# Weight units stored as two blocks of 128 rows of 4096 bytes, in an eight-core hybrid trunk layer

## The chip, the cores and the metric

The kernel runs on the 8 cores of one Trainium2 chip. Each core computes 64 of the 512 positions; the cores exchange nothing. The metric is the device time of the slowest core in microseconds, as the median over runs.

## The reference

One layer on x of 512 x 2048, float32, batch 1:

```
c_act = silu(c);  mod = c_act @ ada_w + ada_b          # 2048 x 12288; six vectors sh1 sc1 gt1 sh2 sc2 gt2
h = rms_norm(x, g) * (1 + sc1) + sh1
z = h @ w_in + b_in                                    # 2048 x 9216: x_rnn, g_rnn, x_pool, g_br
ya = rg_lru(causal_dwconv(x_rnn)) * gelu(g_rnn)        # eight heads, 256 x 256 gates each
yb = multiscale_pool(x_pool)                           # windows 2, 4, 8, 16, then 256 x 256 maps
merged = sig(g_a) * (ya @ proj_a) + sig(g_b) * (yb @ proj_b)
x = x + gt1 * (merged @ w_out)
h = rms_norm(x, g2) * (1 + sc2) + sh2
up = causal_dwconv(h @ w_up)                           # 2048 x 11264
x = x + gt2 * ((silu(u_act) * u_lin) @ w_down)         # 5632 x 2048
return rms_norm(x, final_g)
```

All weights are float32, and every core needs all of them.

## The kernel before

Each core reads the whole set of weights once, some 360 MB, for its own 64 positions, and a window of the sequence for the recurrence. The weights are cut into units. A unit is one SBUF slot of 128 partitions x 2048 float32 (UNIT, 8192 bytes in each partition, 1 MB in all); the eight `w_lru` units ("g") are half as wide. In device memory a unit is a block of its own, 128 rows of 8192 bytes one after the other, so one load moves 128 rows of 8192 contiguous bytes to 128 partitions. The host lays them out so (`blocks`, and the list `shared` in `kernel`).

`stream` gives the order of all units: first the 96 units of `ada_w` (modulation), with those of the recurrent branch (`w_x`, `w_lru`) between them; then the chunks of `chunks`: `gr` (gelu branch), `xp` (pool input), then `gb`, `ga`, `pb`, `pa` (gates and projections) four times, `wo`, and for 11 groups of the feed-forward part `ua`, `ul`, `dn`. `slots` assigns each unit a slot of `raw` (11 slots, 9 of them from the chunks on) and finds the unit that held the slot before.

SP issues every load of weights, in the order of the stream: `load` (L498) waits until the unit before in the same slot is used up (L501, the semaphore that `used` names), and then issues one DMA (L503). The very last unit (`dn`) is loaded in two halves of its columns (`halves`, L447), each with rows of 4096 bytes, so that its first matmuls can start earlier. A few other loads stand in SP's queue among them (L505 to L526: parameters, x, the gate bias `gate_bias` whose rows of 16 tiles are loaded four tiles at a time, x_own), and two output stores at the end (L529).

When a unit has landed, ScalarE makes its rounded high part (`high`, L840), VectorE the low part (`weight_low`, L1138), and TensorE three matmuls of parts (L568 to L570, or L574 to L576). The units of `ada_w` are multiplied on VectorE (`mac_row`, L1152) or TensorE (L593), and those of `dn` by TensorE from the slot as it is (L717). TensorE signals `unit_done`, on which SP waits for the slot. `split_of` (L437) and `halves` take a unit's width from the last dimension of its tensor in memory.

Of the kernel before, what the change touches and what calls it, by code (L numbers as in the profile page):

```python
# [22 lines left out]
P = 128  # L23
SEQ, D, D_FF = 512, 2048, 5632
HEADS, TAPS, FFN_TAPS = 8, 4, 3
# [13 lines left out]
NQ = NT // QT  # L39
GROUPS = FT // QT  # L40
HC = D // HEADS
UNIT = QT * MC
# [3 lines left out]
AQ = NT // AT  # L46
HALF = AC // P


SLOTS = 13  # L50
LATE_HI = 9
G_SLOT = LATE_HI + 1
# [33 lines left out]
BLOCKS = [m * 2 + q for q in range(2) for m in (SC1, SH1)]  # L86
# [65 lines left out]
def slots():  # L152

    units = stream()
    late_from = units.index(units_of(chunks()[1])[0])
    heads_from = units.index(("ada", EARLY, 0))
    raw, hi, loads, last = {}, {}, [0] * SLOTS, {}  # L160
    turns = {"ada": 0, "x": 0, "late": 0, "hi": 0}

    def pick(ring, name):
        turns[name] += 1
        return ring[(turns[name] - 1) % len(ring)]

    for u, key in enumerate(units):
        late = u >= late_from
        if u == late_from:
            turns["late"], turns["hi"] = turns["ada"] % len(ADA_SLOTS), 0  # L170
        if key[0] == "g":
            slot = G_SLOT
        elif late:
            slot = pick(range(LATE_HI), "late")
        elif key[0] == "ada":
            slot = pick(ADA_SLOTS if u >= heads_from else ADA_SLOTS + (G_SLOT,), "ada")
        else:
            slot = pick(X_SLOTS, "x")
        loads[slot] += 1
        raw[key] = slot, loads[slot], last.get(slot)  # L180
        if key[0] == "g":
            hi[key] = slot, last.get(slot)
        last[slot] = key
        if key[0] not in ("ada", "g", "dn"):
            slot = pick(LATE_HI_ORDER if late else EARLY_HI, "hi")
            hi[key] = slot, last.get(slot)
            last[slot] = key
    return raw, hi
# [16 lines left out]
def build(nc):  # L205
    def dram(name, shape, kind="ExternalInput"):
        return nc.dram_tensor(name, shape, F32, kind=kind).ap()
# [5 lines left out]
    consts = dram("consts", [P, NCONST])  # L213
    gate_bias = dram("gate_bias", [EXT, NT, 2 * P])
    w_of = {
        "ada": dram("ada_w", [len(BLOCKS), AQ, P, UNIT]),
        "x": dram("w_x", [HEADS, 2, P, UNIT]),
        "g": dram("w_lru", [HEADS, 1, P, UNIT // 2]),
        "gr": dram("w_gr", [NQ, 4, P, UNIT]),
        "xp": dram("w_xp", [NQ // 2, 4, P, UNIT]),  # L220
        "pw": dram("w_pool", [1, 1, P, UNIT]),
        "ga": dram("w_ga", [NQ, 4, P, UNIT]),
        "gb": dram("w_gb", [NQ, 4, P, UNIT]),
        "pa": dram("w_pa", [NQ, 4, P, UNIT]),
        "pb": dram("w_pb", [NQ, 2, P, UNIT]),
        "wo": dram("w_wo", [NQ, 4, P, UNIT]),
        "ua": dram("w_ua", [GROUPS, 4, P, UNIT]),
        "ul": dram("w_ul", [GROUPS, 4, P, UNIT]),
        "dn": dram("w_dn", [GROUPS, 4, P, UNIT]),
    }  # L230
    out_t = dram("out_t", [P, NT, OWN], "ExternalOutput")

# [2 lines left out]
    raw_at, hi_at = slots()  # L235
    w_keys = [key for key in units if key[0] != "ada"]
# [10 lines left out]
    with ctx:  # L247
# [7 lines left out]
        def at(name, shape, dt, offset):  # L255
            size = 4 * int(np.prod(shape[1:]))
            top[0] = max(top[0], offset + size)
            return nc.alloc_sbuf_tensor_at(name, shape, dt, offset=base + offset), offset + -(-size // 32) * 32


        raw, _ = at("raw", [P, LATE_HI + 2, UNIT], F32, 0)
        w_lo, _ = at("w_lo", [P, LATE_HI + 2, UNIT], F32R, 0)
        w_hi, o = at("w_hi", [P, SLOTS - LATE_HI, UNIT], F32R, 4 * UNIT * LATE_HI)

# [32 lines left out]
        xp, t = at("xp", [P, PT, POOLED], F32, after_rows)  # L297
# [128 lines left out]
        def used(key):  # L426

            name, a, b = key
            if name == "ada":
                return (pe_summed, pe_units.index((a, b)) + 1) if on_pe(a, b) else (mac, macs_before(a, b + 1))  # L430
            return unit_done, w_at[key] + 1

        def loaded(key, j=0):

            return (last_half_in, 16) if j else (raw_in[raw_at[key][0]], 16 * raw_at[key][1])

        def split_of(key):  # L437

            slot, n = raw_at[key][0], w_of[key[0]].shape[3]
            hi = w_hi[:, hi_at[key][0] - LATE_HI]  # L440
            return raw[:, slot, 0:n], hi[:, UNIT - n:] if key[0] == "g" else hi, w_lo[:, slot, 0:n]

# [3 lines left out]

        def halves(key):  # L447

            n, parts = w_of[key[0]].shape[3], 2 if key == w_keys[-1] else 1
            return [slice(j * n // parts, (j + 1) * n // parts) for j in range(parts)]  # L450

        def chunk_end(chunk):
# [43 lines left out]
        @block.sync  # L496
        def _(sp):
            def load(key):  # L498
                slot, _, before = raw_at[key]
                if before:  # L500
                    sp.wait_ge(*used(before))  # L501
                for j, half in enumerate(halves(key)):
                    sp.dma_start(raw[:, slot, half], w_of[key[0]][key[1], key[2], :, half]).then_inc(loaded(key, j)[0], 16)  # L503

            sp.dma_start(par[:], params).then_inc(params_in, 16)  # L505
            for q in range(NQ):
                qs = slice(q * QT, (q + 1) * QT)
                load(units[q])
                sp.dma_start(xT[:, qs], x_t[q]).then_inc(x_in[q], 16)
            sp.dma_start(const[:], consts).then_inc(consts_in, 16)  # L510
            for key in units[NQ:]:
                load(key)
                if key == ("gr", 2, 0):

                    sp.wait_ge(unit_done, w_at[("x", HEADS - 1, 1)] + 1)
                if key in (("gr", 3, 0), ("gr", 3, 2), ("gb", 0, 1), ("gb", 0, 3)):
                    n = (("gr", 3, 0), ("gr", 3, 2), ("gb", 0, 1), ("gb", 0, 3)).index(key)
                    sp.dma_start(gate_b_in[:, 4 * n:4 * n + 4], gate_bias[:, 4 * n:4 * n + 4]).then_inc(bias_in[n], 16)
                if key == ("gb", 0, 0):

                    sp.wait_ge(rec_kept, HEADS)
                    sp.dma_start(par_ffn[:], params_ffn).then_inc(ffn_in, 16)
                if key == ("gb", 1, 0):

                    sp.wait_ge(pooled_lo_made, len(WINDOWS))
                    sp.dma_start(x_own[:], x_own_t).then_inc(x_own_in, 16)  # L526
            for n in range(0, NQ, 2):
                sp.wait_ge(out_made, n + 1)
                sp.dma_start(out_t[:, n * QT:(n + 1) * QT], out_sb[:, n * QT:(n + 1) * QT]).then_inc(out_done, 16)  # L529
            sp.wait_ge(out_done, 16 * NQ)  # L530
# [27 lines left out]
        def _(pe):  # L558
# [3 lines left out]
            def parts(key, k, width, m0, m1):  # L562

                _, hi, lo = split_of(key)
                return hi[:, k * width + m0:k * width + m1], lo[:, k * width + m0:k * width + m1]
# [138 lines left out]
            def down(g, n):  # L704
                key = ("dn", g, n)
                pe.wait_ge(*loaded(key))
                pe.wait_ge(uf_made, g + 1)
                if g == 0 and n == 0:

                    pe.wait_ge(var2, 1)  # L710
                    pe.wait_ge(mod_ready, len(BLOCKS))
                for t in range(QT):
                    if t and t % (QT // len(halves(key))) == 0:
                        pe.wait_ge(*loaded(key, 1))

                    half = slice(t % 2 * OWN, (t % 2 + 1) * OWN)
                    mm = pe.matmul(ps[half, DOWN_BANK + n], uf[:, g % 2, t], down_weights(key, t),  # L717
                                   start=g == 0 and t < 2, stop=g == GROUPS - 1 and t >= QT - 2)
                mm.then_inc(unit_done, 1)
# [112 lines left out]
        def _(act):  # L832
            def high(key):
                if key[0] == "dn":
                    return
                full, hi, _ = split_of(key)
                act.wait_ge(*loaded(key))
                if hi_at[key][1]:
                    act.wait_ge(*used(hi_at[key][1]))
                act.activation(hi, full, ACT.Copy).then_inc(hi_made, 1)  # L840
# [276 lines left out]
        def _(v):  # L1117
# [15 lines left out]
            def weight_low(key):  # L1133
                if key[0] == "dn":
                    return
                full, hi, lo = split_of(key)
                v.wait_ge(hi_made, split_at[key] + 1)
                v.tensor_tensor(lo, full, hi.bitcast(F32), ALU.subtract).then_inc(lo_made, 1)  # L1138
# [410 lines left out]
    return np.ascontiguousarray(w).reshape(n // width, k // (tiles * P), P, tiles * width)  # L1549


# [63 lines left out]
```

## Time and profile before

| | us |
|---|---|
| timed runs, median (lowest, highest) | 1121.34 (1117.04 to 1139.36), 3 runs |
| profiled execution, span of its slowest core | 1127.6 |
| spans of the 8 cores in that execution | 1121.6 to 1127.6 |
| busy: PE, PEld, DVE, ACT | 979.2, 571.0, 809.7, 597.9 |
| DMA queue of the loads, share of 16 engines | 97.1% |

The profiled execution is told by its span alone, from the first to the last instruction; no time around it is listed. It lies 6.3 us above the median of the timed runs. Engines: PE is TensorE's matmuls, PEld its weight loads, DVE VectorE, ACT ScalarE, SP the engine that issues the loads. The DMA share is the mean busy share of the core's 16 DMA engines. A packet is one contiguous piece that a DMA engine moves; the smallest ones are semaphore writes.

### The profile page before, as it was taken

How to read it: one execution, taken by the hardware profiler on the slowest of the kernel's cores; microseconds unless marked ns; L12 is line 12 of the kernel's file. 1: busy time of each engine (PE TensorE's matmuls, PEld its weight loads, DVE VectorE, ACT ScalarE, POOL GpSimd, SP SyncE). 2: the span in 40 equal slices, each digit the busy share in tenths (PEclk: the TensorE clock that was granted, in tenths of full speed). 3: DMA queues.
4: the chain of work that ended last, by engine and by line, in shares of the span. 5: the costliest groups of instructions: out<-in, count | busy, mean ns of one | idle time of the engine just before them, and what ended most of it. 6: DMA issues, size and time to landing. Idle time of an engine off the chain costs nothing.

```text
span 1127.6 us, 11058 instructions; the slowest of 8 cores (1121.6 to 1127.6 us)
## 1 busy us (share of the span) xinstructions
PE 979.2 (87%) x4312; PEld 571.0 (51%) x4312; DVE 809.7 (72%) x848; ACT 597.9 (53%) x542; POOL 3.8 (0%) x15
## 2 busy tenths in 40 slices
PE   4649689999999677999999989999898889888987
PEld 1106367777777344565555545554354335444553
DVE  2456388898898858987888877796667566656673
ACT  2132345656556658866666666674445433544452
POOL 0000000000000000000000000000000000000000
PEclk9758699999999898989999999999998889888989
DMA  9999999999999979999999999999999999999994
GB/s 287 334 337 336 334 336 284 338 333 339 336 333 330 333 259 331 331 331 334 339 340 337 337 339 336 339 338 331 337 347 333 336 343 338 336 339 342 330 336 174
DMA packets 53280, 369.38 MB, mean 328 GB/s; under 512 B 5836, under 2 KB 7788, under 8 KB 9196
## 3 DMA queue, kind: packets, MB, share of 16 engines
q1 hardware_dynamic: 52940, 368.41, 97.1%
q8 instruction: 34, 0.56, 0.2%
q10 hardware_dynamic: 288, 0.26, 0.1%
q14 instruction: 18, 0.15, 0.0%
HBM read 368.12 MB, written 0.52 MB: 327 GB/s over the span
## 4 chain that ended last, share of the span: by engine, by line
DMA 26%; PE 21%; DVE 8%; ACT 5%; issue 2%; DVEq 0%; ACTq 0%
DMA raw<-w_ua 15%; PE ps L568 7%; PE ps L570 6%; PE ps L569 6%; DVE w_lo L1138 6%; ACT w_hi L840 4%; DMA raw<-w_gb 4%; DMA raw<-w_wo 2%; DMA raw<-w_ga 2%; DMA raw<-w_pa 2%; DMA raw<-w_dn 2%; PE ps L717 1%; PE ps L733 0%; ACT L960 0%; PE ps L736 0%
## 5 line engine op out<-in xcount | busy, mean ns | idle before, releaser
L1138 DVE TENSOR_TENSOR w_lo<-raw,w_hi 128x2048 fp32r<-128x2048 f32 (+1 forms) x209 | 467.9, 2248 | 133.8 <-ACT w_hi L840 133.2
L840 ACT ACTIVATE w_hi<-raw 128x2048 fp32r<-128x2048 f32 (+1 forms) x209 | 391.7, 1881 | 254.9 <-DMA raw<-w_ua 92.7
L569 PE MATMUL ps<-w_hi,h_hi 128*67 128x512 f32 (+2 forms) x704 | 286.6, 407 | 0.0
L570 PE MATMUL ps<-w_lo,h_hi 128*67 128x512 f32 (+2 forms) x704 | 286.5, 407 | 0.0
L568 PE MATMUL ps<-w_hi,h_hi 128*67 128x512 f32 (+1 forms) x480 | 199.1, 415 | 52.9 <-DVE w_lo L1138 52.5
L1152 DVE SCALAR_TENSOR_TENSOR acc<-raw,cact,acc 128x1024 f32<-128x1024 f32 x92 | 118.0, 1283 | 63.8 <-DMA raw<-ada_w 62.1
L570 PEld LDWEIGHTS ps<-w_lo,h_hi 128*67 128x67 f32 (+2 forms) x704 | 100.8, 143 | 70.4 <-issue 9.2
L569 PEld LDWEIGHTS ps<-w_hi,h_hi 128*67 128x67 f32 (+2 forms) x704 | 101.4, 144 | 61.7 <-issue 7.3
L568 PEld LDWEIGHTS ps<-w_hi,h_hi 128*67 128x67 f32 (+1 forms) x480 | 68.8, 143 | 115.6 <-DVE w_lo L1138 72.9
L568 PE MATMUL ps<-w_hi,h_lo 128*66 128x512 f32 (+1 forms) x224 | 92.6, 413 | 24.0 <-DVE w_lo L1138 24.0
L574 PE MATMUL ps<-h_hi,w_lo 128*128 128x512 f32 x256 | 104.4, 408 | 7.9 <-DVE h_lo L1131 4.8
L575 PE MATMUL ps<-h_hi,w_hi 128*128 128x512 f32 x256 | 101.4, 396 | 0.0
L576 PE MATMUL ps<-h_lo,w_hi 128*128 128x512 f32 x256 | 101.3, 396 | 0.0
L593 PE MATMUL ps<-raw,cact 128*32 128x512 f32 x352 | 54.7, 708 | 31.6 <-DMA raw<-ada_w 27.4
L717 PE MATMUL ps<-raw,uf 128*64 128x512 f32 x352 | 80.8, 599 | 0.7 <-DMA raw<-w_dn 0.7
L574 PEld LDWEIGHTS ps<-h_hi,w_lo 128*128 128x128 f32 x256 | 49.1, 192 | 32.7 <-issue 12.6
L568 PEld LDWEIGHTS ps<-w_hi,h_lo 128*66 128x66 f32 (+1 forms) x224 | 32.1, 143 | 52.3 <-DVE w_lo L1138 30.7
L576 PEld LDWEIGHTS ps<-h_lo,w_hi 128*128 128x128 f32 x256 | 49.0, 192 | 10.8
L575 PEld LDWEIGHTS ps<-h_hi,w_hi 128*128 128x128 f32 x256 | 49.2, 192 | 9.6
L846 ACT ACTIVATE sums<-ps 128x512 f32<-128x512 f32 x12 | 7.1, 593 | 84.5 <-PE ps L601 84.5
L717 PEld LDWEIGHTS ps<-raw,uf 128*64 128x64 f32 x352 | 23.1, 136 | 44.0 <-issue 39.9
L593 PEld LDWEIGHTS ps<-raw,cact 128*32 128x32 f32 x352 | 8.0, 116 | 57.4 <-DMA raw<-ada_w 39.5
(166 smaller groups left out, 775.9 us busy)
## 6 DMA issues: line engine op xcount, KB each, us to landing
raw<-ada_w SPq DMA_DIRECT2D x96, 1024.0 KB, 19.6
raw<-w_ua SPq DMA_DIRECT2D x44, 1024.0 KB, 19.7
raw<-w_ul SPq DMA_DIRECT2D x44, 1024.0 KB, 21.2
raw<-w_dn SPq DMA_DIRECT2D x43, 1024.0 KB, 18.8
raw<-w_x SPq DMA_DIRECT2D x16, 1024.0 KB, 18.2
raw<-w_gr SPq DMA_DIRECT2D x16, 1024.0 KB, 13.5
raw<-w_gb SPq DMA_DIRECT2D x16, 1024.0 KB, 19.8
raw<-w_ga SPq DMA_DIRECT2D x16, 1024.0 KB, 20.1
```

The costliest lines, as they stand in the source:

```text
L568: pe.matmul(out, a_lo, b_hi, start=start, stop=False)
L569: pe.matmul(out, a_hi, b_hi, start=False, stop=False)
L570: return pe.matmul(out, a_hi, b_lo, start=False, stop=stop)
L574: pe.matmul(out, w_l, b_hi, start=start, stop=False)
L575: pe.matmul(out, w_h, b_hi, start=False, stop=False)
L576: return pe.matmul(out, w_h, b_lo, start=False, stop=stop)
L593: mm = pe.matmul(ps[j * TILE:(j + 1) * TILE, ada_bank(i)], small["cact"][:, t:t + 1].broadcast_to([P, TILE]), w[:, j * MC:(j + 1) * MC], s ...
L717: mm = pe.matmul(ps[half, DOWN_BANK + n], uf[:, g % 2, t], down_weights(key, t), start=g == 0 and t < 2, stop=g == GROUPS - 1 and t >= QT - 2)
L840: act.activation(hi, full, ACT.Copy).then_inc(hi_made, 1)
L846: act.activation(sums[:], ps[:, ada_bank(i)], ACT.Copy).then_inc(sums_kept, 1)
L1138: v.tensor_tensor(lo, full, hi.bitcast(F32), ALU.subtract).then_inc(lo_made, 1)
L1152: v.scalar_tensor_tensor(s, w, c, s, ALU.mult, ALU.add).then_inc(mac, 1)
```

## The change

Every weight tensor in memory gets one more dimension, RUNS = 2, ahead of the partitions: a unit is now two blocks of 128 rows of 4096 bytes (2048 for `w_lru`), the first with the left half of every row and the second with the right half. The row of a slot is put together from two runs that lie 512 KB apart (256 KB for `w_lru`). The load is still one DMA; only the last unit, which was loaded in two halves before, takes one block with each. The contents of the slots in SBUF, the order, the waits and all compute are unchanged.

```diff
+RUNS = 2
...
-        "ada": dram("ada_w", [len(BLOCKS), AQ, P, UNIT]),
-        "x": dram("w_x", [HEADS, 2, P, UNIT]),
-        "g": dram("w_lru", [HEADS, 1, P, UNIT // 2]),
+        "ada": dram("ada_w", [len(BLOCKS), AQ, RUNS, P, UNIT // RUNS]),
+        "x": dram("w_x", [HEADS, 2, RUNS, P, UNIT // RUNS]),
+        "g": dram("w_lru", [HEADS, 1, RUNS, P, UNIT // 2 // RUNS]),
...
-            slot, n = raw_at[key][0], w_of[key[0]].shape[3]
+            slot, n = raw_at[key][0], RUNS * w_of[key[0]].shape[4]
...
-            n, parts = w_of[key[0]].shape[3], 2 if key == w_keys[-1] else 1
+            n, parts = RUNS * w_of[key[0]].shape[4], 2 if key == w_keys[-1] else 1
...
-                for j, half in enumerate(halves(key)):
-                    sp.dma_start(raw[:, slot, half], w_of[key[0]][key[1], key[2], :, half]).then_inc(loaded(key, j)[0], 16)
+                w, cuts = w_of[key[0]][key[1], key[2]], halves(key)
+                for j, half in enumerate(cuts):
+                    if len(cuts) == RUNS:
+                        sp.dma_start(raw[:, slot, half], w[j]).then_inc(loaded(key, j)[0], 16)
+                    else:
+                        sp.dma_start(raw[:, slot, half].rearrange("p (r n) -> p r n", r=RUNS), w.rearrange("r p n -> p r n")
+                                     ).then_inc(loaded(key, j)[0], 16)
...
+def in_runs(w):
+
+    *outer, p, n = w.shape
+    return np.ascontiguousarray(w.reshape(*outer, p, RUNS, n // RUNS).swapaxes(-2, -3))
...
+    shared = {name: in_runs(w) if name.startswith("w_") or name == "ada_w" else w for name, w in shared.items()}
```

The other tensors of `w_of` change in the same way.

## Rows read from the trace of the kernel before

**Rows 1.** The page: busy times, 40 slices, the queue of the loads.
```profile
span 1127.6 us, 11058 instructions; the slowest of 8 cores (1121.6 to 1127.6 us)
...
PE 979.2 (87%) x4312; PEld 571.0 (51%) x4312; DVE 809.7 (72%) x848; ACT 597.9 (53%) x542; POOL 3.8 (0%) x15
...
DMA  9999999999999979999999999999999999999994
GB/s 287 334 337 336 334 336 284 338 333 339 336 333 330 333 259 331 331 331 334 339 340 337 337 339 336 339 338 331 337 347 333 336 343 338 336 339 342 330 336 174
DMA packets 53280, 369.38 MB, mean 328 GB/s; under 512 B 5836, under 2 KB 7788, under 8 KB 9196
...
q1 hardware_dynamic: 52940, 368.41, 97.1%
```

**Rows 2.** Busy time of each engine by stretch: start:end, length, engines, clock, DMA.
```profile
20.00:120.00 100.00, 69.49 (x299) 32.47 (x298) 47.21 (x51) 22.51 (x33) 0.00 (x0) 0.76 1.00 336
395.00:425.00 30.00, 22.04 (x102) 12.40 (x100) 16.07 (x12) 17.18 (x18) 0.00 (x0) 0.90 0.79 261
560.00:1090.00 530.00, 472.31 (x2034) 253.49 (x2033) 379.75 (x396) 283.71 (x190) 0.00 (x0) 0.95 1.00 338
1111.00:1127.60 16.60, 11.34 (x64) 6.33 (x60) 5.84 (x22) 3.70 (x8) 2.45 (x4) 0.93 0.15 55
```

**Rows 3.** The chain that ended last, one group of the feed-forward part: start, length, what.
```profile
901.98 20.04 DMA raw<-w_ua
922.04 1.92 ACT w_hi L840
923.99 2.30 DVE w_lo L1138
926.33 0.69 PE ps L568
```

**Rows 4.** What SP waited for: us in total, times, longest.
```profile
SPq L503 <- PE ps L570: 558.2, 181, 12.2
SPq L503 <- PE ps L576: 135.6, 15, 12.2
SPq L503 <- PE ps L593: 130.5, 29, 18.2
...
SPq L503 <- DVE acc L1152: 61.6, 22, 11.0
SPq L503 <- PE ps L717: 55.8, 36, 1.9
```

**Rows 5.** Loads by tensor: count, KB each, median us from issue to landing.
```profile
raw<-w_ua SPq DMA_DIRECT2D x44, 1024.0 KB, 19.7
```

**Rows 6.** DMA from 560 to 1090 us, then from 20 to 120 us.
```profile
DMA packets 24555, 178.96 MB, mean 338 GB/s; under 512 B 2727, under 2 KB 2727, under 8 KB 2727
...
q1 hardware_dynamic: 24531, 178.63, 99.4%
...
q1 hardware_dynamic: 4724, 33.51, 99.6%
```

**Rows 7.** DMA from 204 to 212 us, then from 137 to 142 us.
```profile
DMA packets 432, 2.65 MB, mean 331 GB/s; under 512 B 47, under 2 KB 47, under 8 KB 171
...
q1 hardware_dynamic: 432, 2.65, 99.3%
...
DMA packets 284, 1.62 MB, mean 324 GB/s; under 512 B 31, under 2 KB 31, under 8 KB 143
...
q1 hardware_dynamic: 282, 1.60, 93.9%
```

**Rows 8.** DMA from 1109 to 1111 us, then from 1100 to 1111 us.
```profile
DMA packets 123, 0.55 MB, mean 274 GB/s; under 512 B 17, under 2 KB 17, under 8 KB 95
...
q1 hardware_dynamic: 123, 0.55, 66.3%
...
DMA packets 623, 3.80 MB, mean 346 GB/s; under 512 B 72, under 2 KB 72, under 8 KB 246
...
q1 hardware_dynamic: 623, 3.80, 92.5%
```

**Rows 9.** DMA from 484 to 490 us, where the gate bias passes.
```profile
DMA packets 434, 2.00 MB, mean 333 GB/s; under 512 B 35, under 2 KB 212, under 8 KB 212
...
q1 hardware_dynamic: 434, 2.00, 104.2%
```

**Rows 10.** Issues on SP, ns min/median/max: w_lru, then gate_bias.
```profile
L503 SPq DMA_DIRECT2D raw<-w_lru x8: 328/328/328, 128.6 to 371.2; - x8
...
L518 SPq DMA_DIRECT2D lo_f<-gate_bias x4: 405/430/661, 450.4 to 473.9; - x4
```

More of the change, by code:

```diff
@@ L215, in build @@
     w_of = {
-        "ada": dram("ada_w", [len(BLOCKS), AQ, P, UNIT]),
-        "x": dram("w_x", [HEADS, 2, P, UNIT]),
-        "g": dram("w_lru", [HEADS, 1, P, UNIT // 2]),
[L219 to L229, printed above, removed]
+        "ada": dram("ada_w", [len(BLOCKS), AQ, RUNS, P, UNIT // RUNS]),
+        "x": dram("w_x", [HEADS, 2, RUNS, P, UNIT // RUNS]),
+        "g": dram("w_lru", [HEADS, 1, RUNS, P, UNIT // 2 // RUNS]),
+        "gr": dram("w_gr", [NQ, 4, RUNS, P, UNIT // RUNS]),
+        "xp": dram("w_xp", [NQ // 2, 4, RUNS, P, UNIT // RUNS]),
+        "pw": dram("w_pool", [1, 1, RUNS, P, UNIT // RUNS]),
+        "ga": dram("w_ga", [NQ, 4, RUNS, P, UNIT // RUNS]),
+        "gb": dram("w_gb", [NQ, 4, RUNS, P, UNIT // RUNS]),
+        "pa": dram("w_pa", [NQ, 4, RUNS, P, UNIT // RUNS]),
+        "pb": dram("w_pb", [NQ, 2, RUNS, P, UNIT // RUNS]),
+        "wo": dram("w_wo", [NQ, 4, RUNS, P, UNIT // RUNS]),
+        "ua": dram("w_ua", [GROUPS, 4, RUNS, P, UNIT // RUNS]),
+        "ul": dram("w_ul", [GROUPS, 4, RUNS, P, UNIT // RUNS]),
+        "dn": dram("w_dn", [GROUPS, 4, RUNS, P, UNIT // RUNS]),
     }
```

## The prediction

> **What bounds the kernel now.** I read the head of the page first [rows 1]. The row to look at is not PE's 87% but the DMA row: the core's 16 DMA engines are busy for nine tenths or more in 38 of 40 slices, and the bytes per slice are nearly flat, 330 to 347 GB/s from slice 16 to the last but one. The queue of the weight loads (q1) alone keeps the engines busy 97.1% of the span. The stretches [rows 2] say it more sharply. From 560 to 1090 us the DMA share is 1.00 at 338 GB/s while PE is busy 472.3 of 530 us (89%), DVE 72%, ACT 54%. In the first stage, where PE is busy 69.5 of 100 us, the rate is 336 GB/s. Very different compute, the same rate: transfers set the pace, and compute follows. The chain of waits [rows 3] agrees: it passes again and again through a weight load and its high-part copy. SP, which issues all loads, mostly waits for a free slot [rows 4], and a 1 MB load takes some 19.7 us from issue to landing [rows 5]. At 338 GB/s 1.049 MB take 3.1 us, so six loads are queued at any time and no engine starves. The one real hole is at 395 to 425 us (share 0.79), where slots come free late; the last 16.6 us hold almost no transfers. Neither is touched.
>
> So the time is, nearly, bytes times engine time per byte. The bytes stay the same. The question is only what a byte costs in runs of 4096 bytes instead of 8192.
>
> **What a row costs now.** From 560 to 1090 us q1 had 24,531 packets in 99.4% of 16 engines [rows 6]: 0.994 x 16 x 530 = 8429 us of engine time. 2727 of the packets are under 512 bytes (the semaphore writes behind each load), and the other 21,804 are rows of 8192 bytes (21,804 x 8192 = 178.6 MB, the row's figure). That is 386.6 ns for a row with its share of semaphore writes, 47.19 us of engine time per MB. From 20 to 120 us it is 0.996 x 1600 / 33.51 = 47.6 us per MB.
>
> **The change part by part.** *More packets.* 340 of the weight loads are of 1 MB: 340 x 128 = 43,520 rows, each now two packets of 4096 bytes; eight `w_lru` loads have rows of 4096, now two of 2048 (1024 packets more). The page's 53,280 packets become about 97,800. The bytes, loads, semaphores, slots and waits are the same, and so are the SBUF layout and all compute. One nanosecond more per row is 43,520 / 16 = 2.72 us on the engines' path.
>
> *The price of 4096-byte packets.* The kernel already has some: those of `w_lru`, whose rows lie densely at a pitch of 4096 bytes exactly as in one of the new blocks, and the two halves of the last unit. From 204 to 212 us [rows 7] q1 held 0.993 x 16 x 8 = 127.1 us; 261 packets are of 8192 bytes and 171 - 47 = 124 of 4096. The former take 261 x 386.6 = 100.9 us, which leaves 26.2 us, 211 ns each. From 137 to 142 us it is 75.1 us, 139 and 112 packets, 53.7 and 21.4 us: 191 ns. Together 47.6 us for 236, 202 ns. Two of them make 382 to 422 ns, about 403, against 386.6. With 2.72 us per ns the bounds of this term are -12 us, +96 us, and +45 us at the pooled value. The subtraction is rough: one per cent more for the rows of 8192 in the same windows moves the pooled price by 7 ns.
>
> A bound below comes from the last two microseconds of loading [rows 8], when the queue runs out: 0.663 x 32 = 21.2 us for 0.55 MB, 38.6 us per MB, 78 of 106 data packets being of 4096 bytes. So an engine with light load moves such a packet in about 158 ns, 316 per row. The engines could carry 18% more than they do now, with short packets too. Something behind them caps the rate, and the flat 336 to 338 GB/s over stages is how a cap looks. This is the choice of the forecast: a cost that belongs to the engine (a few ns per packet) comes out of time in which it now waits for data. The 202 ns do not contradict this. When one load of short rows stands among long ones, a slower engine gives its share away; when all are alike there is nobody to give it to. I take 0 ns for the full units, and +1 us for what is not absorbed beside the hole and at the start.
>
> *Rows of 2048 bytes.* From 484 to 490 us [rows 9] there are 177 packets of about 1 KB: 1.042 x 96 = 100.0 us minus 222 x 386.6 = 85.8 leaves 14.2 us, 80 ns per KB at most (the share is over 1, so it counts some time twice). 4.19 MB at this price instead of 202 ns per 4 KB cost (80 - 50) x 4096 / 16 = 7.7 us at worst; for 2 KB I take a quarter, +2 us.
>
> *Issue on SP.* A plain load takes 328 ns to issue. The one load whose pattern has the form that all get now, several runs in each row (`gate_bias`), takes 405 to 661 ns [rows 10]. So 348 loads cost 27 to 116 us more of SP's time in all, spread over 1100 us in which SP waits 942 us for slots (the five rows of [rows 4]), each load with six in the queue ahead of it: 0. If that cover were gone, each load would start 0.1 to 0.3 us late, which is 3 to 10% of its 3.1 us. How fast packets can be supplied no row bounds firmly: the window of [rows 9] has 434 in 6 us, 72 per us, where 338 / 4.096 = 83 are wanted now. I leave it as a small part of the slower side.
>
> *The end.* The last unit was already loaded in two halves of 4096-byte rows, which now lie densely: 0. The chain behind its landing is the same compute.
>
> **The sum.** 1127.6 us of span + 1 + 2 + 0 = 1130.6 us for the profiled execution. The three timed runs have their median at 1121.3 us, 6.3 below that span, so the forecast is about **1124 us**.
>
> **A page against this change.** The row of the trace that bears on it is again the flat 338 GB/s of [rows 6] with the rows 8192 bytes apart; a second block 512 KB away is in no row. The Trainium skill, page "DMA: Bandwidth & Descriptors", section "Latency and other measured facts", says that copies whose per-partition row pitch is a large power of two lose rate: 207 GB/s at 512 KiB against 214 with padding, and half of that at 4 MiB. By its 3.4% the 1095 us of q1 would grow by 37 us, and the kernel come to about 1158 us, an estimate. Here neighbouring rows stay 4096 bytes apart and only the pair of runs is 512 KB apart, so I give it no more than a part of the slower rival. The same page, section "iDMA fabric", has two cores of an HBM pair loading 1 MiB per DMA in 4 KiB rows at about 702 GB/s together, 351 each; by that the 338 would rise 3.8%, an estimate of about 1081 us. It stands beside the faster rival.
>
> **The rivals.** *Slower, about 1166 us (28%).* Each packet carries a cost that nothing absorbs: the waits for data are per packet or per time and not a cap that all share. For it: the pooled 202 ns inside the running kernel, and that a row whose two runs are 512 KB apart breaks a sequential read in two. Against it: the rate is the same in all stages, and one of two windows shows 191, no loss at all. Price: 403 - 386.6 = 16.4 ns x 2.72 = 45 us on 1121. It decides from 1144 us, where the price is 8 ns per row. At its worst window (211) it is 1121 + 96 = 1217.
>
> *Faster, about 1080 us (22%).* What caps the rate depends on the pattern: 16 engines that start 16 KB apart instead of 32 KB, with shorter runs, collide less. For it: from 1100 to 1111 us [rows 8], with 174 of 551 data packets short, the engine time is 0.925 x 176 / 3.80 = 42.8 us per MB, 351 ns per row. Against it: the queue was running out then, and `w_lru` in mid-kernel shows nothing of the kind. Near half of the difference, 15 ns x 2.72 = 41 us, comes off 1121. PE would stand it: 89% busy becomes 93%. At 11% less, some 120 us, it would have no gap left there, so 1001 us is the floor.
>
> *The rows are not split as said (2%)*: the packets stay at 8192 bytes; 1121 us, and the packet count of the page tells.
>
> **How the numbers follow.** The forecast, the cap holds (48%): 1124 us, own range 1108 to 1143. With the rivals the range is 1080 to 1168: below it lies somewhat under half of the faster case, above it somewhat under half of the slower one, two in ten together. A measurement of this kernel can tell about 2%. Faster by over 2% (below 1099): 0.22. Within 2%: 0.49. Slower by over 2% (above 1144): 0.29.
>
> **What would show each step.** About 97,800 packets, and under 8 KB nearly all of them. From 560 to 1090 us the share stays at 1.00; if the cap holds the rate stays at 335 to 341 GB/s, and the time per 4096-byte packet is 193 ns, half of 386.6. If it is 202 with 324 GB/s, the slower rival holds; at 186 or less the faster one. SP's waits for slots shrink by what issuing costs and stay far from zero. The step on the cap fails if the rate moves by more than 2% either way; the step on SP fails if slices inside the flat stretch fall below 9 tenths while slots are free; the step on compute fails if PE, DVE or ACT durations move.

## The result and the profile after

The changed kernel takes 1146.0 us (median of 4 runs, 1142.3 to 1156.0) against 1120.4 us for the kernel before, whose runs by then had grown to four: a ratio of 1.0244, 95% interval 1.0183 to 1.0305. It is slower by 2.4%; the interval lies wholly above 1, but not wholly above 1.02. The time lies in the range of the prediction, 22 us above its forecast of 1124 us and 20 us below the slower rival's 1166.

The page of the changed kernel, the lines that answer to [rows 1]:

```profile
span 1144.0 us, 11058 instructions; the slowest of 8 cores (1132.6 to 1144.0 us)
...
PE 995.4 (87%) x4312; PEld 579.0 (51%) x4312; DVE 810.3 (71%) x848; ACT 598.5 (52%) x542; POOL 3.8 (0%) x15
...
DMA packets 97824, 369.38 MB, mean 323 GB/s; under 512 B 5836, under 2 KB 7788, under 8 KB 97260
...
q1 hardware_dynamic: 97484, 368.41, 97.6%
```

The bytes are the same to the last digit, and the packets are 97,824 instead of 53,280. The engines are as busy as before and move less: 323 GB/s, not 328. VectorE and ScalarE have their old sums; PE's 995 instead of 979 us belongs to a core with a lower granted clock (0.915 against 0.932), and the transfers set the time there too.

Next come the same 530 us as in [rows 6], on core 2, which was also the core of the profile before. First the packets and the queue, then the stretch with all engines:

```profile
DMA packets 45469, 175.52 MB, mean 331 GB/s; under 512 B 2675, under 2 KB 2675, under 8 KB 45445
...
q1 hardware_dynamic: 45445, 175.20, 99.7%
```

```profile
560.00:1090.00 530.00, 464.96 (x1997) 246.06 (x1996) 371.89 (x393) 276.91 (x186) 0.00 (x0) 0.96 1.00 331
```

Two things matter here. The DMA share is 1.00 as in [rows 2], so no engine starves for packets. And 331 GB/s stand where 338 stood, while PE, DVE and ACT all did a little less in the same window, because they were fed more slowly. Engine time per row of 8192 bytes, counted as in the prediction: 0.997 x 16 x 530 / (175.20 MB / 8192) = 395.3 ns against 386.6, so 8.7 ns more. Times 2.72 us per ns that is 24 us, nearly the whole 25.6 us between the medians. Counted in the same way the eight cores have 392 to 398 ns after the change and 387 to 388 before it, 7.8 ns between their medians.

The chain of waits has the same shape as [rows 3]: in nearly every group of twelve feed-forward units it passes through one such load (core 0: start, length, what):

```profile
872.18 19.55 DMA raw<-w_ua
909.72 20.13 DMA raw<-w_ua
947.58 21.25 DMA raw<-w_ua
```

What did change off the path is SP. These are the slot waits that answer to [rows 4], and the issue of `w_ua` loads (ns min/median/max), both on core 0:

```profile
SPq L508 <- PE ps L576: 433.4, 172, 11.1
SPq L508 <- PE ps L582: 105.6, 15, 11.4
SPq L508 <- PE ps L599: 88.5, 19, 12.0
SPq L508 <- PE ps L723: 54.0, 30, 4.7
```

```profile
L508 SPq DMA_DIRECT2D raw<-w_ua x44: 367/388/1698, 694.5 to 1072.6; - x44
```

The plain load took 328 ns to issue [rows 10]; this one takes 388 in the median, but up to 1698, and on core 2, where the median before was 328, it is 840. SP's slot waits fall from 942 to about 710 us. It costs nothing here, as the DMA share shows.

### The profile page after: what moved, and what is told of

Same layout as the page of the kernel before. It is cut to its first block, busy times and chain, and to the rows that moved or that the text cites. A ratio compares the mean times of both kernels' runs of the same rounds, so it can differ in the third digit from the quotient of the medians.

```text
span 1144.0 us, 11058 instructions; the slowest of 8 cores (1132.6 to 1144.0 us)
## 1 busy us (share of the span) xinstructions
PE 995.4 (87%) x4312; PEld 579.0 (51%) x4312; DVE 810.3 (71%) x848; ACT 598.5 (52%) x542; POOL 3.8 (0%) x15
## 2 busy tenths in 40 slices
DMA packets 97824, 369.38 MB, mean 323 GB/s; under 512 B 5836, under 2 KB 7788, under 8 KB 97260
## 4 chain that ended last, share of the span: by engine, by line
DMA 25%; PE 23%; DVE 9%; ACT 5%; issue 2%; DVEq 0%; ACTq 0%
DMA raw<-w_ua 14%; PE ps L574 7%; DVE w_lo L1144 7%; PE ps L575 7%; PE ps L576 7%; ACT w_hi L846 4%; DMA raw<-w_gb 4%; DMA raw<-w_wo 2%; DMA raw<-w_dn 2%; DMA raw<-w_pb 2%; DMA raw<-w_ga 2%; PE ps L723 1%; PE ps L739 0%; PE ps L582 0%; ACT L966 0%
## 5 line engine op out<-in xcount | busy, mean ns | idle before, releaser
L575 PE MATMUL ps<-w_hi,h_hi 128*67 128x512 f32 (+2 forms) x704 | 290.0, 412 | 0.0
L576 PE MATMUL ps<-w_lo,h_hi 128*67 128x512 f32 (+2 forms) x704 | 289.9, 412 | 0.0
L574 PE MATMUL ps<-w_hi,h_hi 128*67 128x512 f32 (+1 forms) x480 | 202.7, 422 | 49.8 <-DVE w_lo L1144 49.7
L723 PE MATMUL ps<-raw,uf 128*64 128x512 f32 x352 | 88.4, 647 | 0.1
```

The lines of the kernel that those rows point to most:

```text
L574: pe.matmul(out, a_lo, b_hi, start=start, stop=False)
L575: pe.matmul(out, a_hi, b_hi, start=False, stop=False)
L576: return pe.matmul(out, a_hi, b_lo, start=False, stop=stop)
```

## The experiments

Two theories were put against each other. A, the number of packets: every packet costs the DMA engine a fixed time, which memory does not absorb. B, the distance: the jump of 512 KB between the two runs of a row costs. The prediction's cap, behind which small engine costs vanish, was the third.

**The distance taken away.** Memory holds each row's two runs 4352 bytes apart; 256 bytes behind each run are never read.

```diff
+GAP = 64
-        "ada": dram("ada_w", [len(BLOCKS), AQ, RUNS, P, UNIT // RUNS]),
+        "ada": dram("ada_w", [len(BLOCKS), AQ, P, RUNS, UNIT // RUNS + GAP]),
...
+                        sp.dma_start(raw[:, slot, half].rearrange("p (r n) -> p r n", r=RUNS), w[:, :, 0:n]
```

> Packets of 4096 bytes as in the changed kernel, but the two runs of a row lie 4352 bytes apart in memory instead of 512 KB (each run is followed by 256 unused bytes). Theory A (every packet carries a fixed cost that the engine pays in full): no difference from the changed kernel, 1146 us within 8, about 331 GB/s from 560 to 1090 us. Theory B (the jump of 512 KB between the runs costs): back at the time before, 1121 us within 8, and 338 GB/s. The 256 bytes left out may cost something by themselves, which would show as a time above 1146 us.

Measured: 1140.4 us against 1113.4 for the kernel before on the same chip, ratio 1.0255 (1.0201 to 1.0309). The change's own ratio is 1.0244. B is out for the time as a whole: the loss is all there without the jump, unless the unread bytes cost just as much, which the next run, without them, makes unlikely. (Chips differ by a per cent, so ratios are compared and not times.)

**The jump taken away, the memory kept.** Each unit comes by two loads of one dense block of 512 KB, so an engine reads one block to its end before the next.

```diff
+                for j in range(RUNS):
+                    sp.dma_start(raw[:, slot, j * n:(j + 1) * n], w[j]).then_inc(loaded(key, j if len(cuts) == RUNS else 0)[0], 16)
```

> Memory as in the changed kernel, but each unit comes by two loads, one for each dense block of 512 KB, so that no DMA engine jumps between the blocks from packet to packet. Theory A: the packets are as many and as long, plus 16 more semaphore writes for each unit, one on each engine, some 3 to 6 us: 1149 to 1152 us. Theory B: 1121 to 1127 us. Where the time is under 1135 us, the order of the packets matters and not their number.

Measured: 1142.0 us against 1113.4, ratio 1.0250 (1.0226 to 1.0273). The loss is all there without the jump from packet to packet, so the order of the packets does not explain it either. The 3 to 6 us expected for the semaphore writes of 348 more loads do not show: 1.0250 and 1.0244 lie closer together than their intervals are wide, which would hide a cost of that size too. From 560 to 1090 us the two runs move 334 and 333 GB/s on their slowest cores, where 331 was expected of the first; their chip is the faster one by 0.6% (1113.4 against 1120.4 us before the change).

**Four runs.** `RUNS = 4`, packets of 2048 bytes.

> RUNS = 4: packets of 2048 bytes (1024 for w_lru), runs 256 KB apart. Theory A with the price that the change showed, some 25 us for one more packet in each row: three more packets, 75 us, 1196 us within 10. The cap of the prediction, of which a part of the cost is still hidden behind memory: clearly less, 1121 + 40 us or under. If short runs hurt the memory itself: over 1215 us.

Measured: 1185.3 us against 1113.4, ratio 1.0637 (1.0617 to 1.0658), 71 us more. From 560 to 1090 us on its slowest core:

```profile
DMA packets 85236, 169.54 MB, mean 320 GB/s; under 512 B 2582, under 2 KB 2582, under 8 KB 85214
...
q1 hardware_dynamic: 85214, 169.24, 100.0%
```

1.000 x 16 x 530 / (169.24 MB / 8192) = 410.5 ns per row, 23.9 more than before for three more packets, 8.0 each. Rows of two packets cost 8.7 more, rows of four 23.9: the loss goes with the number of packets. The cores of this run differ more than before, from 398 to 414 ns, with a median 21 ns above the kernel before. The expected 75 us hold (71); the 40 us or under of a cap that hides a part are out. The issue of a `w_ua` load takes SP 3136 ns in the median here.

**Only the feed-forward units.** `ua`, `ul` and `dn` alone are cut in two, 131 of the 340 full units.

```diff
+SPLIT = ("ua", "ul", "dn")
...
+                    elif key[0] in SPLIT:
+                        sp.dma_start(raw[:, slot, half].rearrange("p (r n) -> p r n", r=RUNS), w.rearrange("r p n -> p r n")
```

> Only the units of ua, ul and dn are cut into two blocks, 131 of the 340 full units; everything else lies and loads as before. Theory A: the cost goes with the number of packets, 131/340 of the changed kernel's ratio of 1.0244, that is 1.009 to 1.010, 10 us, and the trace shows 331 GB/s from 750 us on and 336 to 338 before. If the loss had come from the first stage or from the switch between the branches, 1.000 to 1.003.

Measured: 1138.0 us against 1126.7, ratio 1.012 (1.008 to 1.016). The expected 1.009 to 1.010 lies inside the interval, no loss does not. The first stages are those of before, so the loss needs nothing from them. On core 2 of this run, ahead of the cut units and among them, and then among them in the kernel before:

```profile
425.00:675.00 250.00, 233.98 (x1027) 138.78 (x1026) 211.26 (x157) 173.05 (x135) 0.00 (x0) 0.98 1.00 336
750.00:1090.00 340.00, 288.60 (x1214) 146.04 (x1213) 212.56 (x261) 148.19 (x97) 0.00 (x0) 0.93 1.00 329
```

```profile
750.00:1090.00 340.00, 297.70 (x1254) 153.99 (x1253) 222.92 (x275) 155.39 (x101) 0.00 (x0) 0.92 1.00 337
```

In one execution the rate falls where the short packets begin, from 336 to 329 GB/s (336 to 338 and 331 were expected).

**Loads alone, first look.** This kernel has no computation and no wait but for landing; it loads one tensor into seven slots, in ten phases with nine forms.

> No computation at all, only SP loading from one tensor of 96 MB into 7 slots, in ten phases with a full drain between them, 32 MB each (16 for the two that load half rows): rows of 8192 bytes; two runs of 4096 512 KB apart; 8192 bytes in a row of memory, but cut into two packets because the halves go to two places in SBUF; runs of 2048; runs of 1024; rows of 16384 bytes; rows of 8192 again; rows of 4096 at a pitch of 512 KB; two runs of 4096 4 MB apart; dense rows of 4096. Theory A: 338 GB/s, then 331 for every form with packets of 4096 bytes, near or far, 317 for 2048, some 290 for 1024, and 342 for 16384. Theory B: the near form at 338, the far one at 331, the one 4 MB apart lower still. If memory were a cap that absorbs the cost of packets, all forms down to 2048 bytes would move at 338.

By stretch on core 0, each within one phase (start:end, length, POOL busy, clock, DMA share, GB/s): rows of 8192, 512 KB apart, near, runs of 2048, runs of 1024, rows of 16384, rows of 8192 again:

```profile
30.00:100.00 70.00, 0.00 (x0) 1.00 1.00 342
132.00:205.00 73.00, 0.00 (x0) 1.00 1.00 335
240.00:310.00 70.00, 0.00 (x0) 1.00 1.01 337
345.00:415.00 70.00, 0.00 (x0) 1.00 0.99 324
455.00:535.00 80.00, 0.00 (x0) 1.00 1.00 303
568.00:640.00 72.00, 0.00 (x0) 1.00 0.99 348
670.00:740.00 70.00, 0.00 (x0) 1.00 0.99 351
```

The order is that of theory A. But the same rows of 8192 bytes move at 342 GB/s first and at 351 later, so a small difference between phases far apart says nothing of their forms. The forms were therefore run again in between each other, below.

The output of this kernel and of the two below is zeros: the whole computation is left out. In their near form a row of 8192 bytes is whole in memory and its halves go to two places in SBUF, so it is two packets with no distance between them.

**Loads alone, with and without the neighbour cores.** The second half runs on cores 0, 2, 4 and 6 only.

```diff
+            for name in ALL:
+                phase(name)
+            mine = sp.value_load(role_sb[0:1, 0:1], min_val=0, max_val=1)
+            with sp.If(mine > 0):
+                for name in EVEN:
+                    phase(name)
```

> Only loads, again without any computation. First eleven phases of 24 MB on all eight cores, the plain rows of 8192 bytes between the others so that drift over the run can be taken out; then six phases on cores 0, 2, 4 and 6 alone, their neighbours being done. Theory A (each packet costs the engine about 9 ns, memory or no memory): with all cores loading, a row costs some 9 to 12 ns more in two packets than in one, near or far; with half of the cores loading, the waits for data go away, rows of 8192 move at some 309 ns per packet, above 400 GB/s, and the two packets of a row take 318 ns, 3% less rate; 1024-byte packets 368 ns per row. Theory C (the waits for data are the engine's own and not shared memory): the rate of the four cores stays near 338 GB/s when their neighbours are done. If memory is a cap that absorbs costs, the forms differ with half of the cores loading and not with all.

> Only loads. All cores: rows of 8192 between phases of the near form, the form 512 KB apart, dense rows of 4096 at a pitch of 512 KB, dense rows of 4096, and left halves of rows of 8192. Then cores 0, 2, 4 and 6 alone: 8192, near, 512 KB apart, 8192, dense 4096, 512 KB apart again, 4 MB apart, near again, 8192. Theory A: with a warm run, the forms with 4096-byte packets agree within 1.5% wherever the two runs of a row lie, 2 to 3% under 8192; alone 400 GB/s against 410. Theory B, the distance: 512 KB apart is slower than near, in both parts, and 4 MB apart slower still. A pitch of 512 KB from row to row was 273 to 287 GB/s in the first run of this kind and should be so again, as then all rows of a load lie a power of two apart and not only the two runs of one row.

Core 0 of the second of these, by stretch. All cores: rows of 8192, near, rows of 8192, 512 KB apart, rows of 8192, row pitch of 512 KB, dense rows of 4096. Then the even cores alone: 8192, near, 512 KB apart, 8192, 4 MB apart:

```profile
10.00:75.00 65.00, 0.00 (x0) 1.00 1.00 333
90.00:155.00 65.00, 0.00 (x0) 1.00 1.00 328
172.00:232.00 60.00, 0.00 (x0) 1.00 0.99 334
250.00:312.00 62.00, 0.00 (x0) 1.00 1.00 326
330.00:390.00 60.00, 0.00 (x0) 1.00 1.00 331
408.00:440.00 32.00, 0.00 (x0) 1.00 1.01 256
458.00:480.00 22.00, 0.00 (x0) 1.00 0.97 314
...
620.00:665.00 45.00, 0.00 (x0) 1.00 1.01 423
685.00:730.00 45.00, 0.00 (x0) 1.00 1.03 410
750.00:795.00 45.00, 0.00 (x0) 1.00 1.03 410
812.00:858.00 46.00, 0.00 (x0) 1.00 1.01 423
...
970.00:1015.00 45.00, 0.00 (x0) 1.00 1.03 410
```

And core 0 of the first. All cores: 8192, near, 8192, 512 KB apart, 8192, 2048, 8192, 512 KB apart again, 16384, near again, 8192; the even ones alone: 2048, 1024, 16384, 8192:

```profile
10.00:75.00 65.00, 0.00 (x0) 1.00 1.00 339
90.00:150.00 60.00, 0.00 (x0) 1.00 1.00 333
165.00:225.00 60.00, 0.00 (x0) 1.00 1.00 338
245.00:305.00 60.00, 0.00 (x0) 1.00 1.00 328
320.00:380.00 60.00, 0.00 (x0) 1.00 1.00 338
395.00:460.00 65.00, 0.00 (x0) 1.00 0.98 324
478.00:535.00 57.00, 0.00 (x0) 1.00 1.00 336
555.00:615.00 60.00, 0.00 (x0) 1.00 1.00 338
632.00:690.00 58.00, 0.00 (x0) 1.00 1.01 344
710.00:765.00 55.00, 0.00 (x0) 1.00 1.00 343
785.00:845.00 60.00, 0.00 (x0) 1.00 1.00 349
...
1005.00:1060.00 55.00, 0.00 (x0) 1.00 1.05 388
1075.00:1130.00 55.00, 0.00 (x0) 1.00 1.10 348
1150.00:1195.00 45.00, 0.00 (x0) 1.00 1.01 430
1210.00:1255.00 45.00, 0.00 (x0) 1.00 1.01 423
```

With the rate R in GB/s a row of 8192 bytes takes an engine 16 x 8192 / R ns. That gives (ns per row; the rate R in brackets):

| bytes per packet | even cores alone | all cores | inside the kernel (rows above, [rows 6]) |
|---|---|---|---|
| 16384 | 304.8 | 381 (344) | |
| 8192 | 309.9 | 392 (334), 388 (338) | 387.8 |
| 4096 | 319.7 | near 394 (333), 400 (328); 512 KB apart 400 (328), 402 (326) | 396.0 |
| 2048 | 337.8 | 404.5 (324) | 409.6 |
| 1024 | 376.6 | 433 (303) | |

Alone, the steps are +9.8, +27.9 and +66.7 ns for one, three and seven packets more: 9.3 to 9.8 ns each. That is theory A's fixed cost with nothing else beside it. The distance is worth nothing there: near, 512 KB and 4 MB apart are all at 410. With all eight cores loading, every form is slower, by 56 to 82 ns per row, and most of the steps remain. Against the rows of 8192 around it, one more packet costs 6 ns near and 8 to 12 ns at 512 KB, three cost 16 to 17, and seven cost 49 to 59 (303 against 342 and 351). Inside the kernel they are 8.2 and 21.8. So with three or seven packets more, some 60 to 90% of their cost stays visible. One phase shows none of it: the second one of the form 512 KB apart moved at 338, beside 336 of rows of 8192. The 1 to 5 ns between the near and the far form with all cores are no more than such phases differ by; the whole kernels, 1.0255 near and 1.0244 far, leave the distance less than one per cent. Theory C of that run, that the waits for data are the engine's own, is out: with the neighbours done the rows of 8192 go from 331 to 349 up to 423 GB/s.

Every row of a load 512 KB from the next is another matter: 256 GB/s, 0.77 of the 331 of rows of 8192 before it and 0.82 of the 314 of dense rows of 4096 behind it. The Trainium skill, page "DMA: Bandwidth & Descriptors", section "Latency and other measured facts", has 207 GB/s at this pitch against 214 with padding, for copies between tensors in device memory. The trace agrees in the direction for the pitch between rows, and the loss of these loads is larger. For two runs of one row with dense rows beside them no such loss shows: 410 GB/s at all three distances.

No form with longer rows gave a reason for a third kernel. Rows of 16384 bytes move at 430 instead of 423 GB/s with the neighbours idle, and at 344 and 348 with all cores loading, among phases of 8192-byte rows at 336 to 351. The kernel before stays the fastest of the full kernels.

## Why the prediction was right or wrong

*What bounds the kernel*: right. The DMA share stayed at 1.00, and the time followed the time per byte: 24 of 25.6 us are 43,520 rows at 8.7 ns more.

*The number of packets*: right, 97,824 for about 97,800.

*The cap*: this is the step that failed. "This is the choice of the forecast: a cost that belongs to the engine (a few ns per packet) comes out of time in which it now waits for data", and the term for the full units was 0 ns. It measured 8.7 ns. The case given 48% ended at 1143 us, and 1146.0 lies beyond it; the range holds the time only because it also counted in the slower rival. The prediction's own signs fell between the two: 198 ns per packet, with 193 for the cap and 202 for the slower rival, and a rate lower by 2.1%, where the cap was to fail at 2%. The spare that the prediction saw is real, 309.9 ns alone against 388 with all cores. (By its own 316 ns against 386.6 the rate could rise by 22%, not 18; 18% is the time saved.) What does not follow is that the wait shrinks by what the engine needs more. With packets of 1024 bytes the engine alone needs 66.7 ns more per row, and 49 to 59 of them stay with all cores loading; with 2048 bytes 16 to 17 of 27.9 stay. The wait gives back between a tenth and four tenths, and the rest adds up. The equal rate in all stages, which the prediction took for the mark of a cap, fits this just as well: the same rows meet the same waits. Why the waits keep most of their length is not settled by these runs.

*The price of 4096-byte packets inside the kernel*: the right way to look, with too large a result. The two windows [rows 7] gave 16.4 ns per row and the kernel shows 8.7; the bounds of -4.6 and +35 held it. With 8.7 in the slower rival's own sum it would have been 1145 us. As the prediction warned, its subtraction puts every other difference in those windows on the few short packets. The light-load window [rows 8] gave 316 ns for a row in short packets; alone the probes show 319.7.

*Rows of 2048 in `w_lru`* (+2 us): not measured apart. By the table 2048-byte packets cost some 7 ns per 4096 bytes over one packet, that is 1024 x 7 / 16, under 1 us.

*SP*: nothing on the path, as said, but the size was wrong. The prediction gave 27 to 116 us more of issuing in all; the issues on core 0 add up to 447 us instead of 152, single ones take up to 1698 ns, beyond the 661 of [rows 10], and the slot waits that cover them shrank by 230 us. With four runs the issues add up to 1061 us of core 0's 1182.5 us, and the engines were still busy all the time.

*The faster rival*: its mechanism, engines that collide less with 16 KB between them, did not show in any form. The Trainium skill's 702 GB/s for a pair (page "DMA: Bandwidth & Descriptors", section "iDMA fabric"), 351 for each core, is in no run here: with all eight cores loading, packets of 4096 bytes moved at 314 to 343 in the dense, near and far forms above.

*The slower rival*: right in its mechanism, a cost per packet of which little is absorbed, and about twice too dear. Its second thought, a broken sequential read, is out by the kernel with the near runs (1.0255).

*The end* and *the compute*: as said on the same core. On core 2 the last landing on the chain is 17.0 us ahead of the end, before and after. On core 0, the slowest after the change, it is 19.2 us, with a granted clock of 0.80 in the last 16.6 us.

## What to carry to other kernels

Where the DMA share is 1.00 at a steady rate, count packets as well as bytes: one more packet on each row cost 8.7 ns of engine time, 2.4% of this kernel with rows of 8192 bytes and 6.4% with four packets each. Time that engines spend waiting for data was little of a cushion for such costs here; only a run in which the engine gets slower can show whether it absorbs anything. And where the two pieces of a row lay, next to each other or 512 KB apart, mattered by less than these runs resolve, while neighbouring rows were dense.

## What the runs showed of the hardware

- The neighbour cores cost a stream of 8192-byte rows about a fifth of its rate: 423 GB/s on four cores alone, 331 to 351 with all eight.
- One more packet costs a DMA engine 9.3 to 9.8 ns when the neighbour cores are idle, with packets from 1024 to 8192 bytes.
- Issuing a load takes SP longer the more packets it has: medians for `w_ua` of 328 ns for 128 packets, 368 to 840 by core for 256, and 3029 to 3394 for 512. In the last kernel this is not the making of the load alone (the least was 991 ns, as against 367 with 256 packets); what SP waits for in it is open.
- In one phase of the first of the two paired probes, the form 512 KB apart with the even cores alone, the engines of core 0 stopped almost wholly for some 4 us and the phase ended with 14 us at about 27 GB/s, about a sixteenth of the 423 of all 16 engines. Each character is 2 us from 920 to 1000 us:

```profile
DMA  9999999999999999999999991299999961000018
GB/s 412 422 420 416 401 406 397 403 397 408 412 408 399 397 406 399 401 397 408 412 410 365 395 393 37 39 383 401 414 385 375 363 281 47 27 27 27 25 32 315
```

The same form in the other probe had no such tail on this core, though the near form had one on cores 2, 4 and 6 (DMA shares of 0.73, 0.60 and 0.68 from 730 to 770 us). Its cause is open, and the readings above are taken from stretches without it.
